# One hybrid-mixer trunk on 8 cores: the pooling map's weights loaded third, the first input awaited tile by tile, a bias moved to GpSimd, the last MLP quarter taken by segment, and a work order computed from other durations

**Trace summary.** How to read it: one execution, slowest core, us unless ns; L and a number is a source line. 1 busy time by engine, 2 the same in 40 slices (tenths; PEclk the granted TensorE clock), 3 DMA queues, 4 the chain that set the end, 5 groups by cost and what they waited for, 6 DMA issues and landing times.

```text
span 2982.1 us, 48212 instructions; the slowest of 8 cores (2965.0 to 2982.1 us)
## 1 busy us (share of the span) xinstructions
PE 2817.1 (94%) x14770; PEld 1334.1 (45%) x14770; DVE 1894.0 (64%) x4298; ACT 1162.4 (39%) x1888; POOL 570.7 (19%) x994
## 2 busy tenths in 40 slices
PE   3799979999999999999999999999999999999996
PEld 1344434444444444444444444444444444444443
DVE  1546464677665766677667776767766676677336
ACT  2442434254532544336352454524443263522111
POOL 2341414121111111111111111111111111111001
PEclk7899999999999999999999999999999999999998
DMA  9468878796657567557566557575666575745652
GB/s 206 67 101 124 130 106 132 113 143 106 100 86 113 85 98 103 87 91 118 84 107 100 85 93 107 80 125 82 100 100 99 85 113 82 113 66 124 99 77 79
DMA packets 283505, 306.28 MB, mean 103 GB/s; under 512 B 12120, under 2 KB 274936, under 8 KB 283256
## 3 DMA queue, kind: packets, MB, share of 16 engines
q0 software_dynamic: 272512, 269.04, 61.0%
q1 hardware_dynamic: 10496, 34.09, 3.8%
q10 hardware_dynamic: 248, 0.08, 0.0%
HBM read 563.56 MB, written 8.65 MB: 192 GB/s over the span
## 4 chain that ended last, share of the span: by engine, by line
PE 79%; DVE 7%; DMA 5%; issue 4%; ACT 3%; another core or an unknown queue 1%; DVEq 0%; POOL 0%; ACTq 0%; SPq 0%; POOLq 0%
PE PS L956 27%; PE PS L947 26%; PE PS L843 12%; PE PS L930 7%; DMA MR<-w_in 3%; PE PS L885 2%; PE PS L939 2%; DVE WS L1181 2%; DMA FR<-w_ff 1%; PE PS L827 1%; ACT HN L1082 1%; DVE YM L1275 1%; DVE C L1257 1%; ACT H L1095 0%
## 5 line engine op out<-in xcount | busy, mean ns | idle before, releaser
L947 PE MATMUL PS<-XB,FR 128*128 128x512 bf16 x4096 | 918.1, 380 | 22.4 <-DMA FR<-w_ff 9.2
L956 PE MATMUL PS<-FR,H 128*128 128x512 bf16 x4096 | 920.9, 380 | 12.4 <-DVE H L1324 6.8
L956 PEld LDWEIGHTS PS<-FR,H 128*128 128x128 bf16 x4096 | 397.9, 98 | 489.7 <-issue 27.4
L947 PEld LDWEIGHTS PS<-XB,FR 128*128 128x128 bf16 x4096 | 395.8, 98 | 491.8 <-issue 35.9
L843 PE MATMUL PS<-XB,MR 128*128 128x512 bf16 x1984 | 462.5, 381 | 12.9 <-DMA MR<-w_in 9.8
L1324 DVE TENSOR_TENSOR H<-H 128x512 bf16<-128x512 bf16 x512 | 213.5, 424 | 405.8 <-ACT H L1095 400.8
L1095 ACT ACTIVATE H<-PS 128x512 bf16<-128x512 f32 x512 | 292.4, 599 | 421.6 <-PE PS L947 420.6
L1337 DVE TENSOR_TENSOR XF<-XF,PS 128x512 f32<-128x512 f32 x384 | 256.6, 685 | 162.5 <-PE PS L956 162.1
L984 ACT ACTIVATE XH<-XF 128x1024 bf16<-128x1024 f32 x112 | 118.5, 1058 | 474.6 <-DVE XF L1318 474.6
L843 PEld LDWEIGHTS PS<-XB,MR 128*128 128x128 bf16 x1984 | 186.2, 98 | 226.2 <-issue 25.5
L634 POOL DMA_DIRECT2D FR<-w_ff x144 | 129.2, 898 | 588.7 <-PE PS L947 318.8
(11 more groups left out here) (140 smaller groups left out, 2652.2 us busy)
## 6 DMA issues: line engine op xcount, KB each, us to landing
FR<-w_ff POOLq DMA_DIRECT2D x144, 1024.0 KB, 9.7
MR<-w_in POOLq DMA_DIRECT2D x77, 1024.0 KB, 10.3
MR<-w_out POOLq DMA_DIRECT2D x32, 1024.0 KB, 10.3
XF<-x SPq DMA_DIRECT2D x16, 512.0 KB, 15.8
LNG<-ln_g SPq DMA_DIRECT2D x16, 512.0 KB, 5.7
LNB<-ln_b SPq DMA_DIRECT2D x16, 512.0 KB, 6.6
y<-XF SPq DMA_DIRECT2D x16, 512.0 KB, 2.8
FR<-w_in POOLq DMA_DIRECT2D x3, 1024.0 KB, 44.0
```

What stands on the lines that cost most here:

```text
L947: ins = e.matmul(ps[:, :], lhsT=W[:, k, (j % 4) * 128:(j % 4 + 1) * 128], rhs=XB[:, k, tok], start=k == 0, stop=k == 7)
L956: ins = e.matmul(ps[:, :], lhsT=H[:, j, p:p + 128], rhs=W[:, j, :], start=j == 0, stop=j == 7)
```

**Timings so far.**

| | before |
|---|---|
| time, median of 3 runs (lowest, highest) | 2984.92 us (2981.68, 3024.87) |
| profiled execution, its own time | 2983.48 us |
| its span, slowest core (core 4); all cores | 2982.1 us; 2965.0 to 2982.1 |
| granted TensorE clock, mean of that core | 0.983 |
| PE busy | 2817.1 us (94%) |
| DVE, ACT, POOL busy | 1894.0, 1162.4, 570.7 us (64%, 39%, 19%) |
| PE busy from 42 to 78 us | 0.04 us, clock 0.56, DMA share 1.04 |
| PE busy from 90 to 120 us | 25.39 us |
| PE busy from 200 to 2850 us | 2587.16 of 2650 us, clock 0.99 |
| PE busy from 2960 to 2982 us | 0 us (DVE 18.07) |

**Computes.**

```python
D_MODEL = 1024; BATCH = 8; SEQ = 2048; DEPTH = 4; D_FF = 4096
N_MLSTM_HEADS = 4; HEAD_DIM = 128; POOL_WINDOWS = (2, 4, 8, 16)
def hybrid_mixer(x, w_in, b_gate, w_conv, hn_g, w_pool, pool_scale, w_out):
    u = x @ w_in
    qk = jax.nn.silu(causal_conv(u[..., OFF_Q:OFF_V], w_conv)).astype(jnp.float32)
    ...
    h = mlstm_chunkwise(q, k, v, i_pre, f_pre).reshape(B, S, N_MLSTM_HEADS, HEAD_DIM)
    mu = h.mean(-1, keepdims=True)
    var = jnp.square(h - mu).mean(-1, keepdims=True)
    h = ((h - mu) * lax.rsqrt(var + LN_EPS)).reshape(B, S, D_MLSTM) * hn_g.astype(jnp.float32)
    y_m = (jax.nn.sigmoid(u[..., OFF_O:OFF_P].astype(jnp.float32)) * h).astype(x.dtype)
    y_p = multiscale_pool(u[..., OFF_P:D_IN], w_pool, pool_scale)   # trailing means minus the token, then a 128x128 map per group
    return jnp.concatenate([y_m, y_p], axis=-1) @ w_out
def squared_relu_mlp(x, w1, w2):
    return jnp.square(jax.nn.relu(x @ w1)) @ w2
def reference(x, ...):
    for l in range(DEPTH):
        mix = hybrid_mixer(x, w_in[l], b_gate[l], w_conv[l], hn_g[l], w_pool[l], pool_scale[l], w_out[l])
        x = layer_norm(ALPHA * x + mix, ln1_g[l], ln1_b[l])
        x = layer_norm(ALPHA * x + squared_relu_mlp(x, w_ff1[l], w_ff2[l]), ln2_g[l], ln2_b[l])
    return x
```

**Change tried.**

- The load of WP moves from behind the five weight tiles and the constants to third place: o, gate columns, q, WP, p, k, v.
- Each of the first segment's four casts waits for its own input tile; the transposes of the parameters move from the start of PE's and DVE's programs to just ahead of the first gate step.
- The bias of the heads' normalisation (minus mean times inverse deviation) was one DVE operation behind GpSimd's power; now DVE writes the negated mean ahead of it, and GpSimd multiplies, right behind the power.
- In the last MLP block, the last quarter is done first for segment 2 (its f1 and f2 steps) and then for segment 3. Its four weight tiles are then in use together, so the last one is loaded into the mixer's ring.
- `schedule` gets other constants: durations of the small PE steps (0.22 where 0.45 stood, and the like), LEAD 2.5 in place of 1.6, a rule that takes an MLP step when the simulated DVE is more than 4 us behind PE, input times per tile, and `lns2` of a block only behind the last `lna1` of the block that follows. The order of all steps is computed anew from these.

```diff
--- before.py
+++ after.py
@@ -25,13 +25,16 @@
 MRING = 2
 FBANKS = (0, 1, 2, 3, 4, 5, 6, 7)
 MBANKS = (0, 1, 2, 3, 4, 5, 6, 7)
-LEAD = 1.6
+LEAD = 2.5
+CALM = 0.9
+LATE = 4.0
 DMA_US = 7.5
 DMA_LAT = 3.0
 DVE_FROM = 1
 ROWS_US = 7.0
 GT_AT = (1, 2, 4)
-X_AT = (13.0, 46.0, 56.0, 66.0)
+X_AT = (6.0, 46.0, 56.0, 66.0)
+X_STEP = 2.6
 M_AT = (15.0, 20.0, 32.0, 38.0, 26.0)
 
 
@@ -108,9 +111,14 @@
     return w
 
 
-def mlp_stream(b, l, segs):
+def mlp_stream(b, l, segs, last):
     w = []
     for q in range(4):
+        if q == 3 and b == last:
+            for s in segs:
+                w += [Want("f1", l, s, (q, j), b) for j in range(8)]
+                w += [Want("f2", l, s, (q, hf, c), b) for c in range(4) for hf in range(2)]
+            continue
         for wt in range(2):
             w += [Want("f1", l, s, (q, j), b) for s in segs for j in range(4 * wt, 4 * wt + 4)]
         if q < 3:
@@ -121,9 +129,9 @@
 
 
 N_BANKS = {"dconv": 0, "silu": 0, "gt2": 2, "oo": 2, "dc": 2, "gt0": 0, "hn": 0, "cast0": 0, "lns1": 0, "lna1": 0, "lns2": 0, "lna2": 0}
-U = 0.2139
+U = 0.2157
 PE_US = {"gate": 8 * U, "o": 8 * U, "pool": 8 * U, "proj": 8 * U, "v": 8 * U, "outp": 8 * U, "f1": 8 * U, "f2": 8 * U, "conv": 4 * U,
-         "pmap": U, "gt1": 0.3, "gt2": 0.5, "gt3": 0.3, "ktr": 0.45, "s": 0.4, "oo": 1.1, "dc": 0.5, "ht": 0.45, "tr0": 0.9, "tr1": 0.9, "tr2": 0.9}
+         "pmap": U, "gt1": 0.13, "gt2": 0.34, "gt3": 0.22, "ktr": 0.22, "s": 0.22, "oo": 0.45, "dc": 0.24, "ht": 0.22, "tr0": 0.45, "tr1": 0.45, "tr2": 0.45}
 SEM = 0.12
 
 
@@ -166,11 +174,11 @@
     if k == "s":
         return [("DVE", 0.7, ["PE"], 1)]
     if k == "oo":
-        return [("DVE", 3.0, ["PE"], 0), ("POOL", 1.1, ["DVE"], 0)]
+        return [("DVE", 3.15, ["PE"], 0), ("POOL", 1.5, ["DVE"], 0)]
     if k == "dc":
         return [("DVE", 1.7 if i < 3 else 0.9, ["PE"], 1)] + ([("ACT", 0.65, ["DVE"], 0)] if i < 3 else [])
     if k == "hn":
-        return [("DVE", 0.2, [("oo", l, s, i, "POOL")], 0), ("ACT", 1.9, ["DVE"] + ([("ht", l, s, i - 1, "PE")] if i else []), 0)]
+        return [("ACT", 1.9, [("oo", l, s, i, "POOL")] + ([("ht", l, s, i - 1, "PE")] if i else []), 0)]
     if k == "ht":
         return [("DVE", 1.4, ["PE"], 1)]
     if k == "outp":
@@ -233,6 +241,11 @@
 M_FIRST = {("o", 0): 0, ("proj", 0): 1, ("proj", 4): 2, ("v", 0): 3, ("pool", 0): 4, ("outp", 0): 5, ("outp", 4): 6}
 
 
+def x_at(x):
+
+    return X_AT[x.s] + (X_STEP * x.i if x.s == 0 else 0.0)
+
+
 def m_slot(i):
 
     if i < 5:
@@ -272,12 +285,18 @@
     per_seg = len(mixer) // len(order)
     share = []
     for b, (l, segs) in enumerate(blks):
-        mlp += mlp_stream(b, l, segs)
+        mlp += mlp_stream(b, l, segs, len(blks) - 1)
         for s in segs:
             norm2 += norm_stream(2, l, s, l == L - 1)
         n0 = l * NSEG + segs[-1] + 1
         n1 = n0 if b + 1 == len(blks) else blks[b + 1][0] * NSEG + blks[b + 1][1][-1] + 1
         share.append((n0 * per_seg, n1 * per_seg, 64 * len(segs)))
+
+    after = {}
+    for b, (l, segs) in enumerate(blks):
+        nl, ns = blks[min(b + 1, len(blks) - 1)]
+        for s in segs:
+            after[(l, s)] = ("lna1", nl, ns[-1], 3, "DVE")
     streams = {"norm2": norm2, "norm1": norm1, "mixer": mixer, "mlp": mlp}
     pos = dict.fromkeys(streams, 0)
     free = dict.fromkeys(("PE", "ACT", "DVE", "POOL", "SP", "DMA"), 0.0)
@@ -314,17 +333,21 @@
                     return None
                 t = max(t, landed["m"][wi])
             if n == "mlp":
-                wi = x.b * 16 + x.i[0] * 4 + (x.i[1] // 4 if x.kind == "f1" else 2 + x.i[1])
-                if wi >= len(landed["f"]):
+                wi, ring = x.b * 16 + x.i[0] * 4 + (x.i[1] // 4 if x.kind == "f1" else 2 + x.i[1]), "f"
+                if wi == len(blks) * 16 - 1:
+                    wi, ring = len(order) * 7, "m"
+                if wi >= len(landed[ring]):
                     return None
-                t = max(t, landed["f"][wi])
+                t = max(t, landed[ring][wi])
             return t
         deps = []
         for p in parts(x):
             deps += [d for d in p[2] if not isinstance(d, str)]
         t = need_time(deps)
         if t is not None and x.kind == "cast0":
-            t = max(t, X_AT[x.s])
+            t = max(t, x_at(x))
+        if x.kind == "lns2" and after[(x.l, x.s)] not in end:
+            return None
         if t is not None and x.kind in ("lna1", "lna2") and rows not in (None, (x.kind, x.l)):
             if rows_i < 3:
                 return None
@@ -345,7 +368,9 @@
                 if b != cur:
                     cur, mlp_done = b, 0
                 m0, m1, fu = share[b]
-                if mixer_done > m0 + (m1 - m0) * LEAD * mlp_done / fu:
+                ahead = mixer_done - m0
+                part = (m1 - m0) * mlp_done / fu
+                if ahead > part * LEAD or (free["DVE"] - free["PE"] > LATE and ahead > part * CALM):
                     pick = "mlp"
         else:
             pick = min((n for n in at if at[n] is not None), key=lambda n: at[n])
@@ -375,7 +400,7 @@
         if pick == "mixer":
             mixer_done += 1
         for eng, us, deps, frees in parts(x):
-            t = max([free[eng], X_AT[x.s] if x.kind == "cast0" else 0.0] + [end[d if not isinstance(d, str) else key + (d,)] + SEM for d in deps])
+            t = max([free[eng], x_at(x) if x.kind == "cast0" else 0.0] + [end[d if not isinstance(d, str) else key + (d,)] + SEM for d in deps])
             if eng == "POOL" and x.kind == "proj" and us > 1:
                 end[key + ("DG",)] = t + us
             if x.kind in ("lna1", "lna2") and eng == "DVE":
@@ -498,6 +523,7 @@
         DN2 = sb("DN2", [128, 4], F32)
         VE = [sb(f"VE{i}", [128, 4], F32) for i in range(2)]
         SS = [sb(f"SS{i}", [128, 4], F32) for i in range(2)]
+        MN = [sb(f"MN{i}", [128, 4], F32) for i in range(2)]
         NB = [sb(f"NB{i}", [128, 4], F32) for i in range(2)]
         LST = {w: sb(f"LST{w}", [128, 2, 6], F32) for w in (1, 2)}
         LMV = {w: [sb(f"LMV{w}{i}", [128, 2], F32) for i in range(2)] for w in (1, 2)}
@@ -527,6 +553,7 @@
         m_landed = [sem(f"mixer_w_landed{i}") for i in range(MRING)]
         gw_landed = sem("gw_landed")
         wp_landed = sem("wp_landed")
+        x0_landed = [sem(f"x0_landed{i}") for i in range(4)]
         x_landed = [sem(f"x_landed{i}") for i in range(NSEG)]
         rows_landed = sem("rows_landed")
         prm_landed = sem("prm_landed")
@@ -560,7 +587,7 @@
         act_cb = sem("act_cb")
         dve_hs = sem("dve_hs")
         pool_ss = sem("pool_ss")
-        dve_nb = sem("dve_nb")
+        pool_nb = sem("pool_nb")
         act_hn = sem("act_hn")
         dve_ym = sem("dve_ym")
         dve_mix = sem("dve_mix")
@@ -627,6 +654,7 @@
         def pool_program():
             q, e = Queue(nc.gpsimd), nc.gpsimd
             ft, mt = list(f_tiles()), list(m_tiles())
+            mt.append(ft.pop())
             nf, nm = 0, 0
 
             def fill_f(i):
@@ -650,7 +678,9 @@
 
             fill_m(0)
             fill_gw(0)
-            for nm in (1, 4, 2, 3):
+            fill_m(1)
+            fill_wp(0)
+            for nm in (4, 2, 3):
                 fill_m(nm)
             nm = 5
             e.memset(ONESR[:], 1.0).then_inc(consts_made, 1)
@@ -663,7 +693,6 @@
                 e.affine_select(out=dst[:], in_=ONESF, pattern=[[1, 128]], compare_op=op, fill=0.0, base=0,
                                 channel_multiplier=-1).then_inc(consts_made, 1)
             q.wait_ge(consts_made, 22)
-            fill_wp(0)
             for kind, l, s, i, b, banks in steps:
                 g = l * 4 + s
                 if kind == "gate":
@@ -706,11 +735,12 @@
                     e.tensor_copy(out=PHALO[:, i, :], in_=PB[i % 2][:, 512:528]).then_inc(pool_phalo, 1)
                 elif kind == "oo":
                     n = g * 4 + i
-                    q.wait_ge(dve_hs, n * 13 + 13)
+                    q.wait_ge(dve_hs, n * 14 + 14)
                     if n >= 2:
                         q.wait_ge(act_hn, n - 1)
-                        q.wait_ge(dve_nb, n - 1)
                     e.tensor_tensor(out=SS[i % 2][:, :], in0=VE[i % 2][:, :], in1=NHALF[:, :], op=ALU.pow).then_inc(pool_ss, 1)
+                    q.wait_ge(pool_ss, n + 1)
+                    e.tensor_tensor(out=NB[i % 2][:, :], in0=MN[i % 2][:, :], in1=SS[i % 2][:, :], op=ALU.mult).then_inc(pool_nb, 1)
                 elif kind in ("lns1", "lns2"):
                     w = int(kind[3])
                     n = g * 4 + i
@@ -741,7 +771,7 @@
             def load_x(s):
                 for c in range(4):
                     t = s * 4 + c
-                    e.dma_start(out=XF[:, t, :], in_=x_d[t * 128:(t + 1) * 128, :]).then_inc(x_landed[s], 16)
+                    e.dma_start(out=XF[:, t, :], in_=x_d[t * 128:(t + 1) * 128, :]).then_inc(x_landed[s] if s else x0_landed[c], 16)
 
             def load_g(r):
```

(48 more changed lines are left out.)

**Predicted.** The prediction took PE as the bound, busy 2817 of 2982 us, with gains at the two ends and a little between. Start 26, input tiles 1, end 9, order 6: 2985 - 26 - 1 - 9 - 6 = 2943 us, range 2924 to 2962.

**After the run.** The kernel now needs 2.7% less time.

| | before | after |
|---|---|---|
| time, median (lowest) | 2984.92 (2981.68) | 2903.09 (2901.79) us |
| ratio after to before, 95% interval | | 0.973 (0.9701 to 0.9758) |
| profiled execution: span, slowest core | 2982.1 (core 4) | 2901.4 (core 5) us |
| median of the eight cores' spans | 2974.4 | 2891.2 us |
| granted clock, mean of the slowest core | 0.983 | 0.991 |

The kernel became 82 us faster. The forecast was 2943 us, range 2924 to 2962. In some executions one die or both had a lower clock and took longer: a time with an interval is a median that can count one or two of them (which lifts it by less than 1.5 us), a time without one is that of the other executions alone (one or two), and of such a profiled execution only the other die is read.

What follows compares the result with a forecast made beforehand.

Steps and rivals of the forecast that it cites:

- The start: Kernel start: WP issued third ends PE's 36 us wait, but PE waits some 10 us for tile k; gives 26 us.
- The input tile by tile: Kernel start: waiting for the input per tile gives about 1 us, since the gate weights landed only near 20.
- The end: Last MLP quarter by segment: four layer norms run beside segment 3's matmuls; the end comes some 9 us sooner.
- The bias is off PE's path: Heads' normalisation: the bias on GpSimd lies off PE's path; no term in the sum.
- The new order may take back about 6 us: Between the two ends: new order acts on 63 us of PE idle; better durations may regain about 6, the uncertain term.
- idle for only 63 us: From 200 to 2850 us: PE idles only 63 us, so gains lie at the two ends and a little between.
- The way named for the other side: Eight block boundaries: new order makes PE wait some 7 us more at each, eating both gains, ending near 2995 us.

**Why the prediction was wrong.**

The main cause of the measured outcome (2984.92 to 2903.09 us): the load of the pooling maps, which had held TensorE still for 36 us, was issued third instead of last. With that alone changed the kernel took 2947.68 us, 37 us less by the times and 35 by the spans of the slowest and of the median core. About as much, 36.8 us, came from the middle of the kernel, where the move of the heads' bias to GpSimd and the new order of steps work together; with the bias alone moved the kernel took 2965.41 us, 18 to 20 less, and with the old order back in the changed kernel 2940.59 us, 24 to 38 more than the changed kernel. The end gave about 8. The forecast of 2943 us went wrong in the middle, to which it gave 6 us, and by 8 us at the start, to which it gave 27.

**The start: right cause, mis-sized term.** The prediction took 36 us of waiting off and put some 10 us back, because it held the work on the ring FR right behind the first pooling map (at 82.64 us before) to be on the weight tile of k, still on its way until 54 to 59 us. That work begins with a projection of the pooling group, whose tile p lies in the same ring and had long landed. In front of it, TensorE now also waits 3.32 us for VectorE. So TensorE was ready for the k tile only at 52.6 us, and waited for it for 0.66 us; the tile itself was later by some 3 us, not by 5 to 10 (median of the ring's three tiles from issue to landing: 47.1 us against 44.0). The first V projection came 32.5 us sooner with the load's move alone and 35.2 in the changed kernel, not 26 or 27. A row that names only the ring does not tell the tile; the program's list of steps does.

**The input tile by tile: right, and small.** About 1 us was forecast. The first gate matmul moved from 21.97 to 20.30 us, and its wait of 3.12 us is now for the gate weights.

**The end: right in kind, a little too large.** Nine us were forecast from taking the last quarter by segment (its own figures, 2946 + 4 x 5.7 us against 2979.4, would give 10.6). TensorE's end lies 16.6 us before the span's, against 24.7; 2.56 us of these 8.1 are paid back where segment 3's `f2` waits for squares behind segment 2's norms. No run took this part back alone.

**"The bias is off PE's path": wrong.** The prediction gave the move of the heads' bias to GpSimd nothing. The bias is one VectorE operation of 0.15 us, 64 times, and none of TensorE's rows named it as a long wait. But VectorE runs its list in order. Here is one such place in the kernel before: GpSimd's power, VectorE's work after it, the bias, and ScalarE's step that needs it.

```profile
704.03 1.05 POOL L713 TENSOR_TENSOR SS<-VE,NHALF 128x4 f32<-128x4 f32 x1 [5.26 <-DVE VE L1249]
...
706.91 1.23 DVE L1181 TENSOR_TENSOR_SCAN WS<-PB 128x512 f32<-128x512 bf16 x1 [0.92 <-ACT PB L1024]
...
709.29 1.28 DVE L1334 SCALAR_TENSOR_TENSOR XF<-XF,PS 128x512 f32<-128x512 f32 x2
710.12 1.89 PE L956 MATMUL PS<-FR,H 128*128 128x512 bf16 x8 [0.36 <-DVE XF L1334]
710.49 0.16 DVE L1267 SCALAR_TENSOR_TENSOR NB<-MV,SS 128x4 f32<-128x4 f32 x1
...
710.79 1.50 ACT L1082 ACTIVATE HN<-PS,NB,SS 128x128 bf16<-128x128 f32 x4 [4.19 <-DVE NB L1267]
```

The power is there at 705.08; the bias is made at 710.49, behind a scan, small steps that follow it and two adds; ScalarE stands idle for 4.19 us meanwhile, with everything behind it in its own list. Here TensorE has other work. Over the kernel ScalarE's idle time for the bias is 177.0 us in 60 waits (first line, kernel before). With the bias on GpSimd, right behind the power, it is 42.0 (second line, kernel after):

```profile
  DVE NB L1267: 177.0, 60
```
```profile
  POOL NB L743: 42.0, 9
```

ScalarE is only 40% busy, and the profile page's sentence that idle time of an engine that is not the bottleneck costs nothing was read too broadly: what stood behind the wait in ScalarE's list (casts for transposes, evictions that free banks) was what TensorE waited for in many small pieces. With the bias alone moved in the kernel before, TensorE's waits for ScalarE fell from 19 to 12 us on the slowest core, and the stops of TensorE from the first V projection on from 120 to 71; the kernel gained 18 us by the median core. The Trainium skill's page "Trainium Architecture — The Big Picture", section "Inside one NeuronCore", says that each engine has its own instruction stream and that they meet only at semaphores; the trace agrees, with 60 waits of one engine for a 0.15 us operation that stood late in another's stream.

**"The new order may take back about 6 us": wrong, and it hangs on the bias.** Putting the old order back in the changed kernel cost 24 to 38 us, and TensorE's waits for VectorE from the first V projection on rose from 17 to 34 us on the slowest core. Of its parts, the rule on `lns2` (2904.03 us without it) and the new durations (2902.42 us without them) are worth nothing that can be seen; the larger lead and the rule that takes an MLP step when the simulated VectorE is over 4 us behind are worth 22 to 27 us together (2925.20 us without both), the rule alone 12 to 22. This rule puts MLP steps between the heads' steps: by the program's own list 224 of them stand between `oo` (the heads' output, with the power) and `hn` (their normalisation), 147 without the rule, 141 before. Each brings a square or an add on VectorE, and had the bias still been there, it would have come later still. That was measured: the changed kernel with the bias back on VectorE took 2966.96 us, 64 more, and 2951.44 us, 48 more, when the order was computed with it in mind. The bias then ran 6.5 and 5.5 us after the power's end (mean of 64 places; 4.8 before). ScalarE's idle time for it did not grow (160.9 and 168.3 us, 177.0 before); what grew was TensorE's waits for ScalarE, 65 and 44 us against 17 in the changed kernel. The second of these times is no better than the kernel before with the pooling maps' load alone moved (2947.68 us), although it has the new order and the better end as well. So in these runs the new order was a gain only where the bias had left VectorE, and two terms that were each set near zero made 37 us together.

**What TensorE's rows could show and what not.** The sum was bounded by "idle for only 63 us" between 200 and 2850 us, and that bound was too tight: a third of the middle's gain, 12.2 of 36.8 us, is in PE's busy figure, not in its idle time. That part is idle time too, drawn as busy. In the kernel after, a row of eight matmuls is drawn with 1.89 us, but the next row begins 1.72 us after it:

```profile
37.09 1.89 PE L881 MATMUL PS<-XB,FR 128*128 128x512 bf16 x8
38.81 1.89 PE L881 MATMUL PS<-XB,MR 128*128 128x512 bf16 x8
```

So where TensorE stops, the last matmul's drawn end hides some 0.17 us of the stop. From the first V projection to TensorE's end its records show 120 stops before and 42 after: 78 fewer, at 0.17 us each, are 13 us. The clock gave nearly nothing here. The mean granted clock of the slowest core is 0.983 before and 0.991 after, and (1 - 0.983) x 2982 is 51 us of full-clock time lost, (1 - 0.991) x 2901 is 26; but most of the difference lies ahead of the first V projection, where TensorE had stood still for 36 us (kernel before, then kernel after: the clock is the third figure from the end):

```profile
0.00:113.60 113.60, 52.48 (x289) 26.06 (x290) 23.73 (x58) 39.24 (x54) 40.25 (x93) 0.82 0.80 153
```
```profile
0.00:78.40 78.40, 51.64 (x273) 24.68 (x274) 22.41 (x56) 37.37 (x52) 39.70 (x93) 0.98 1.04 203
```

These are 20 and 2 us lost, the stretches behind TensorE's end (clock 0.58 and 0.62) another 10 and 6, and for the middle 20 and 19 are left. The Trainium skill's page "Perfetto Trace Analysis", section "Identifying the Most-Contended Engine", says that matmul busy time is no good measure of how close a kernel is to roofline, because matmuls are pipelined; the trace agrees with that warning, since the busy figure fell by 12 us for the same work.

**The way named for the other side** (some 7 us more waiting at each of eight block boundaries, near 2995 us; 2943 + 8 x 7 would be 2999) did not come: waits for weight tiles of the MLP in the middle are 10.1 us in 4 waits after and 12.0 in 2 before.

What stays open: the parts do not add up exactly. By the median core, the pooling maps' load (35), the bias alone (18) and the end (about 6 net) make 59, while the changed kernel in the old order, which has all of them, is 50 below the kernel before. Two of its cores were slowed by their clock at the start, and from the first V projection on its median core lost 18 us of full-clock time, against 14 with the bias alone moved; the rest of the 9 us is not explained. LEAD alone, the end alone and the input tile by tile alone were not tried.

**What to carry to other kernels.**

A small operation between two engines costs not its own time but its place in the list of the engine that does it: look at when its inputs were ready and when it ran, and try it on the engine that made its last input. Idle time of a half-idle engine is harmless only if nothing that the bottleneck needs stands behind it in that engine's list. And when a new order of work is judged, ask which of the other changes it leans on: here a rule that fills gaps with more work for one engine gained nothing as long as a short, urgent operation stood in that engine's queue.

**What the runs showed of the hardware.**

Two cores of one run (the changed kernel in the old order) were granted a clock that lay between its two levels of 1.2 and 2.4 GHz for much of the first 190 us, with the same program as their neighbours. The same stretch, on core 1 and then on core 2:

```profile
120.00:160.00 40.00, 36.16 (x157) 15.04 (x154) 21.94 (x42) 18.34 (x23) 17.29 (x30) 0.79 0.62 80
```
```profile
120.00:160.00 40.00, 31.66 (x170) 14.54 (x169) 22.29 (x45) 25.16 (x34) 20.39 (x37) 1.00 0.63 90
```

Core 1, at 0.79, is busier (36.16 us) and does fewer matmuls (157 against 170). From 125 to 190 us its granted clock was 0.81, and over that whole stretch it stood at that one level:

```profile
125.00:190.00 65.00, 60.07 (x254) 25.18 (x253) 25.98 (x56) 33.78 (x47) 28.04 (x53) 0.81 0.68 87
```

The span of core 1 was 2938.5 us and that of core 2 2924.2, so a difference of 14 us between two kernels' slowest cores can go with this; but cores 3 and 4 of the same execution lie as far apart without it (2911.2 and 2925.5), and the median over the cores is the safer figure.

The two profiled executions that show this clock show it by pairs of cores, not by the die. Here it was cores 0 and 1. In the profiled execution of the changed kernel with the bias back on VectorE, cores 4 and 5 stood at 0.81 from 500 to 1200 us, while cores 6 and 7 had 0.99 and 1.00; from 2200 to 3000 us cores 6 and 7 stood at 0.81 and cores 4 and 5 at 1.00.

The time to landing of a small load went with what stood ahead of it: WP's 128 KB landed 68.7 us after its issue behind five tiles of 1 MB, and 26.2 us after it behind two (23.8 with its load's move alone).
